# Scan of a hybrid encoder: small heads' products with 64 moved columns written as two products on separate column halves of the array

**Profile.** How to read it: one execution, slowest core, us unless ns; L and a number is a source line. 1 busy time by engine, 2 the same in 40 slices (tenths; PEclk the granted TensorE clock), 3 DMA queues, 4 the chain that set the end, 5 groups by cost and what they waited for, 6 DMA issues and landing times. The chain is left out here.

```text
span 4321.9 us, 61238 instructions
## 1 busy us (share of the span) xinstructions
PE 4093.2 (95%) x24576; PEld 3545.0 (82%) x24576; DVE 2215.2 (51%) x3183; ACT 1370.7 (32%) x2213; POOL 1152.9 (27%) x640
## 2 busy tenths in 40 slices
PE   7999886999999998899999999789998899999999
PEld 6888765999999997788888888678886788888887
DVE  5643366666666666643333333566663333333334
ACT  4321364444444443421111111434543311111112
POOL 1121264333333432411111111223331211111113
PEclk8999877999999998999999999799999999999999
DMA  4231594111111113311111111300003211111112
GB/s 128 77 98 63 153 306 161 60 59 51 63 50 60 55 40 132 109 47 39 39 36 34 36 39 39 108 10 7 4 1 114 77 39 39 39 39 39 39 39 97
DMA packets 205554, 288.00 MB, mean 67 GB/s; under 512 B 31216, under 2 KB 148272, under 8 KB 205376
## 3 DMA queue, kind: packets, MB, share of 16 engines
q1 hardware_dynamic: 205376, 285.50, 20.1%
HBM read 207.47 MB, written 77.99 MB: 66 GB/s over the span
## 5 line engine op out<-in xcount | busy, mean ns | idle before, releaser
L846 DVE TENSOR_TENSOR top_acc<-top_acc,ffn_down 128x512 f32<-128x512 f32 x600 | 412.2, 687 | 358.6 <-PE ffn_down L111 357.9
L109 PE MATMUL ffn_up<-hT_ffn_high,ffn_w_high 128*128 128x512 f32 (+1 forms) x1536 | 544.3, 354 | 4.9 <-DVE hT_ffn_low L808 4.9
L111 PE MATMUL ffn_up<-hT_ffn_high,ffn_w_low 128*128 128x512 f32 (+1 forms) x1536 | 544.0, 354 | 0.0
L110 PE MATMUL ffn_up<-hT_ffn_low,ffn_w_high 128*128 128x512 f32 (+1 forms) x1536 | 543.9, 354 | 0.0
L109 PE MATMUL ffn_down<-ffn_w_high,ffn_f_high 128*128 128x512 f32 x1280 | 498.6, 390 | 0.0
L110 PE MATMUL ffn_down<-ffn_w_low,ffn_f_high 128*128 128x512 f32 x1280 | 498.3, 389 | 0.0
L111 PE MATMUL ffn_down<-ffn_w_high,ffn_f_low 128*128 128x512 f32 x1280 | 497.9, 389 | 0.0
L835 DVE TENSOR_TENSOR ffn_square<-ffn_relu 128x512 f32<-128x512 f32 (+1 forms) x192 | 146.8, 765 | 640.9 <-ACT ffn_relu L761 640.9
L791 POOL TENSOR_TENSOR ffn_w_low<-up_w_raw,ffn_w_high 128x2048 fp32r<-128x2048 f32 x32 | 147.5, 4610 | 734.1 <-ACT ffn_w_high L767 721.3
L109 PEld LDWEIGHTS ffn_up<-hT_ffn_high,ffn_w_high 128*128 128x128 f32 x1536 | 290.7, 189 | 46.5 <-issue 5.5
L794 POOL TENSOR_TENSOR ffn_w_low<-up_w_raw,ffn_w_high 128x2048 fp32r<-128x2048 f32 x32 | 147.0, 4595 | 671.9 <-ACT ffn_w_high L753 671.9
(11 more groups left out here) (477 smaller groups left out, 8918.6 us busy)
## 6 DMA issues: line engine op xcount, KB each, us to landing
up_w_raw<-in_w_ff SPq DMA_DIRECT2D x64, 1024.0 KB, 5.5
s_tm_both<-prepare_tb SPq DMA_DIRECT2D x20, 512.0 KB, 7.0
s_fm_dir<-prepare_fd SPq DMA_DIRECT2D x20, 512.0 KB, 5.9
scan_tb<-s_tm_both SPq DMA_DIRECT2D x20, 512.0 KB, 3.8
scan_fb<-s_fm_both SPq DMA_DIRECT2D x20, 512.0 KB, 4.7
scan_fd<-s_fm_dir SPq DMA_DIRECT2D x20, 512.0 KB, 5.0
up_w_raw<-s_x SPq DMA_DIRECT2D x20, 512.0 KB, 4.8
top_acc<-in_w_in_even SPq DMA_DIRECT2D x18, 512.0 KB, 5.3
```

The lines of the kernel that those rows point to most:

```text
L109: pe.matmul(out, stationary[0], moving[0], start=start, stop=False)
L110: pe.matmul(out, stationary[0], moving[1], start=False, stop=False)
L111: return pe.matmul(out, stationary[1], moving[0], start=False, stop=stop)
L846: dve.tensor_tensor(a, a, out_of(u), ALU.add).then_inc(added, 1)
```

**Timings so far.**

| | before |
|---|---|
| time, median of 3 runs | 4326.65 us (4324.95 to 4332.65) |
| the profiled execution's own time | 4323.73 us |
| its span | 4321.9 us |
| PE busy | 4093.2 us (95%) |
| PEld busy (weight loads, beside PE) | 3545.0 us (82%) |
| DVE / ACT / POOL busy | 2215.2 / 1370.7 / 1152.9 us |
| mean granted TensorE clock | 0.964 |
| scan's products, first to last start | 691 to 1672 us |

**Task.**

```
RWKV_HEADS, RWKV_N = 8, 64

def step(S, inp):
    r_t, w_t, k_t, v_t, a_t, b_t = inp
    Sa = jnp.einsum('bhvk,bhk->bhv', S, a_t)
    S = S * w_t[:, :, None, :] + Sa[..., None] * b_t[:, :, None, :] + v_t[..., None] * k_t[:, :, None, :]
    return S, jnp.einsum('bhvk,bhk->bhv', S, r_t)
...
_, o = lax.scan(step, jnp.zeros((B, H, N, N), jnp.float32), xs, reverse=reverse)
```

**Change tried.** Every product of `right`, `solve` and `outs` is issued twice: once with the first 64 columns of the stationary tile, writing PSUM partitions 0 to 63, and once with the last 64, writing partitions 64 to 127. This holds for the products with the state too, which move 128 columns. In `outs` the update of the state is also cut by head: each head's 64 stationary columns meet only its own 64 moved columns, so a pair of heads fills 64 columns of the bank and not 128, and VectorE adds it to the state in two additions of 64 partitions instead of one of 128. The chain's count of VectorE's links per turn goes from 36 to 40.

```diff
--- before.py
+++ after.py
@@ -1333,7 +1333,7 @@
     X_UNITS = UNITS - RQ
     SUM_CONSTS, SHIFT_CONSTS, CONSTS, CLEARED = 16 * 3, 16 * 4, 16 * 6, 12
     DVE_TILES = 7
-    PER_DVE, DVE_BEFORE = 36, 11
+    PER_DVE, DVE_BEFORE = 40, 11
     HALF = P // 2
     LOWER, UPPER = slice(0, HALF), slice(HALF, P)
 
@@ -1675,43 +1675,51 @@
                                          start=True, stop=True)
                     last.then_inc(s["g_state"], 1)
 
+            def by_halves(out, stationary, moving, start, stop):
+
+                for part in (LOWER, UPPER):
+                    last = pe.matmul(out[part], stationary[:, part], moving, start=start, stop=stop)
+                return last
+
+            def slot_of(g, h):
+                return ps[:, g + 2, h * RN:(h + 1) * RN]
+
             def right(i, g):
                 d, half = direction[g], g % 2
                 for pair in range(2):
-                    pe.matmul(pair_slots(g + 2, pair), AR[d][:, 2 * half + pair, 0, :], S_r[d][:, 2 * half + pair, :, :],
+                    by_halves(pair_slots(g + 2, pair), AR[d][:, 2 * half + pair, 0, :], S_r[d][:, 2 * half + pair, :, :],
                               start=True, stop=False)
                     for h in (pair, 2 + pair):
                         head = head_of(half, h)
-                        last = pe.matmul(ps[:, g + 2, h * RN:(h + 1) * RN], A_v[g][:, h, :],
-                                         tb[d][:, 2, head * RN:(head + 1) * RN], start=False, stop=(h == 2 + pair))
+                        last = by_halves(slot_of(g, h), A_v[g][:, h, :], tb[d][:, 2, head * RN:(head + 1) * RN],
+                                         start=False, stop=(h == 2 + pair))
                 last.then_inc(s["right"], 1)
 
             def solve(i, g):
                 pe.wait_ge(s["right_out"], 4 * i + g - 1)
                 for h in range(GR):
-                    last = pe.matmul(ps[:, g + 2, h * RN:(h + 1) * RN], XT[g][:, h, :], R[g][:, h, :], start=True, stop=True)
+                    last = by_halves(slot_of(g, h), XT[g][:, h, :], R[g][:, h, :], start=True, stop=True)
                 last.then_inc(s["solved"], 1)
 
             def outs(i, g):
                 d, half = direction[g], g % 2
                 pe.wait_ge(s["u"], 4 * i + g - 1)
                 for pair in range(2):
-                    pe.matmul(pair_slots(g + 2, pair), AR[d][:, 2 * half + pair, 1, :], S_r[d][:, 2 * half + pair, :, :],
+                    by_halves(pair_slots(g + 2, pair), AR[d][:, 2 * half + pair, 1, :], S_r[d][:, 2 * half + pair, :, :],
                               start=True, stop=False)
                     for h in (pair, 2 + pair):
                         head = head_of(half, h)
-                        o = ps[:, g + 2, h * RN:(h + 1) * RN]
-                        pe.matmul(o, A_o[g][:, h, :], U[g][:, h, :], start=False, stop=False)
-                        pe.matmul(o, A_ov[g][:, h, :], tb[d][:, 2, head * RN:(head + 1) * RN], start=False,
-                                  stop=(h == 2 + pair))
+                        by_halves(slot_of(g, h), A_o[g][:, h, :], U[g][:, h, :], start=False, stop=False)
+                        by_halves(slot_of(g, h), A_ov[g][:, h, :], tb[d][:, 2, head * RN:(head + 1) * RN],
+                                  start=False, stop=(h == 2 + pair))
                 for pair in range(2):
                     k = 2 * half + pair
-                    o = ps[:, g + 2, 256 + pair * P:256 + (pair + 1) * P].rearrange("p (a n) -> p a n", a=2)
-                    pe.matmul(o, BK[d][:, 0, k * P:(k + 1) * P], U[g].rearrange("p (a b) n -> p b a n", a=2)[:, pair, :, :],
-                              start=True, stop=False)
-                    last = pe.matmul(o, BK[d][:, 1, k * P:(k + 1) * P],
-                                     tb[d][:, 2, k * P:(k + 1) * P].rearrange("p (a n) -> p a n", a=2),
-                                     start=False, stop=True)
+                    for part, moving in enumerate((U[g], tb[d][:, 2, k * P:(k + 1) * P])):
+                        for a, rows in enumerate((LOWER, UPPER)):
+                            of_head = moving[:, 2 * a + pair, :] if part == 0 else moving[:, rows]
+                            last = pe.matmul(ps[rows, g + 2, 256 + pair * RN:256 + (pair + 1) * RN],
+                                             BK[d][:, part, k * P + a * RN:k * P + (a + 1) * RN], of_head,
+                                             start=(part == 0), stop=(part == 1))
                 last.then_inc(s["outs"], 1)
 
             def one_turn(i, more):
@@ -2193,7 +2201,9 @@
                 o = out[:, bass.ds(tile(d, i), 1), GW + half * 4 * RN:GW + (half + 1) * 4 * RN].rearrange(
                     "p o (b a n) -> p (o a) b n", a=2, n=RN)
                 state = S_r[d][:, 2 * half:2 * half + 2, :, :].rearrange("p k a n -> p (k a) n")
-                link(dve.tensor_tensor(state, state, heads(ps[:, g + 2, 256:512], RN), ALU.add))
+                for a, rows in enumerate((LOWER, UPPER)):
+                    of_head = S_r[d][rows, 2 * half:2 * half + 2, a, :]
+                    link(dve.tensor_tensor(of_head, of_head, heads(ps[rows, g + 2, 256:384], RN), ALU.add))
                 dve.tensor_tensor(o, o, ps[:, g + 2, 0:4 * RN].rearrange("p (a b n) -> p a b n", a=2, n=RN),
                                   ALU.add).then_inc(s["outs_used"], 1)
                 link(dve.tensor_tensor(state, state, bc(rest[d][:, 2 * half:2 * half + 2, :].rearrange("p k a -> p (k a)"), RN),
```

**Estimate beforehand.** The prediction took TensorE to bound the kernel where the change acts. A gain of 86 us, less 12 us for mode changes and 13 us for waits, left 61 us: 4266 us, range 4240 to 4306 us.

**Outcome.** Change in run time: -1.3%.

| | before | after |
|---|---|---|
| time, median | 4326.47 us (4324.95 to 4332.65, 4 runs) | 4270.68 us (4264.9 to 4273.33, 4 runs) |
| ratio to before, 95% interval | | 0.9867 (0.9849 to 0.9884) |
| profiled execution, its span | 4323.73, 4321.9 us | 4272.87, 4270.9 us |
| mean granted clock | 0.964 | 0.963 |

The account below looks back on a forecast made before the run.

Parts of the forecast that it names:

- That the halves run side by side though they share all rows: In right, solve and outs: column halves overlap like the last level's 64 by 64 products, 0.115 us a small product, not 0.22.
- strongest risk: Halves sharing all 128 rows run one after the other; products with the state double, 35 us; time 4374 us.
- The gross gain: Per turn, 64 small products in right, solve, outs plus 16 of the state's update: 80 x 0.107 = 8.6 us; 86 us over 10 turns.
- Products with the state at no change: The 16 products a turn with the state still move 128 columns and keep their 0.22 us.
- Changes of the array's mode: TensorE changes between whole array and halves six times a turn, 0.2 us lost each, 12 us in all.
- Waits that come out: ScalarE's copies and VectorE's joins, hidden before: wide heads' levels in between and last outs wait perhaps 1.3 us a turn, 13 us.
- The sum: Over the 10 turns: 86 - 12 - 13 = 61 us saved, giving 4266 us.

**Why the prediction was right.**

**Main cause.** In the scan, TensorE is busy without a gap, and a float32 product with 64 moved columns held it as long as one with 128, 0.22 us. Written as two products on the two column halves of the array, which run side by side, it holds it for 0.115 us. When the same half products were issued one half after the other, half a product alone took 0.115 us, and the whole kernel 4338.8 us, 11 us above the kernel before that ran beside it (4327.75) and 68 us above the changed one. So the gain comes from two halves at work at once, and not from the smaller load alone. Both are needed: a product on the whole array took 0.22 us with 64 or with 128 moved columns, half a product took 0.115 us with 64 and 0.22 us with 128. That agrees with the reading that the load of 128 stationary columns held the small product, and it says why a product with the state, which moves 128 columns in each half, gained nothing. By the Trainium skill, TensorEngine Tiling (Array Packing), Key Properties, different tiles can load and multiply in parallel; the trace agrees, with starts 0.01 us apart in the last level's products and two halves in the time of one.

**That the halves run side by side though they share all rows.** The prediction took this from 64 by 64 products that differ in rows too, and named the opposite as its strongest risk, with 4374 us. It held.

**The gross gain.** Predicted 80 products x 0.107 us = 8.6 us a turn. The pace measured is the one assumed. Undoing the 16 products of the state's update alone cost 4 x (2.51 - 1.99) us in their blocks, less 4 x 0.1 us behind them, 1.7 us a turn, and 16 x 0.107 = 1.7 us is what had been counted.

**Products with the state at no change.** Right: moving 128 columns in each half, they still start 0.22 us apart.

**Changes of the array's mode, counted as 0.2 us for each of six round trips a turn.** A round trip is the change from products on the whole array to products on column halves and back. This term was too small. With the products with the state put back on the whole array, one more round trip stood in each group, and the group took 0.80 us where it had taken 0.45. The same 0.35 us is in the changed kernel around an outs: the whole-array block ahead of it lasts 0.98 us where it lasted 0.89, the outs 1.99 us where its products' pace gives 1.82, and the block behind it 0.99 us for 0.89 (1.09 where another outs follows it). Six of these are 2.1 us a turn, and over nine turns 19 us, where 12 us had been set down in all. The Trainium skill, TensorEngine Tiling (Array Packing), Key Properties, says that a change of tiling mode drains TensorE; the trace agrees in that each change costs time, 0.35 us for there and back.

**Waits that come out, counted as 1.3 us a turn.** This was somewhat too much: 0.8 us is lost to VectorE at the sums for the next turn, 6.9 us in nine turns. One place was right, the last outs. The other was not: the wide heads' levels in between brought no new wait in the view of waits, and the level between the two solves takes 1.16 us in the usual turn, hardly more than the 1.09 us of the same level between two outs. Moving the last outs forward on VectorE removed the wait at the sums and brought one of 12.6 us a few products later; the time was 4272.5 us, no faster. Two of the multiplications that then followed took 1.64 and 1.52 us beside GpSimd's products, where they had taken 0.69 us each.

**The sum.** Per turn 8.6 - 2.1 - 0.8 = 5.7 us, and 5.6 us is what the traces show, where 8.6 - 1.2 - 1.3 = 6.1 us was forecast. Two terms missed in opposite directions, 0.9 us too little for the changes of mode and 0.5 us too much for the waits, so part of the closeness is luck. The last turn, which has hardly any changes of mode and no such wait, gave 8.7 us. The scan is 9 x 5.6 + 8.7 = 59 us shorter, forecast 61; the time fell 55.8 us, to 4270.7 us, forecast 4266. The few microseconds between the scan and the total are not explained by the change as far as these runs tell: the scan began at 690.4 us in the one trace of the kernel before and between 694.2 and 701.2 us in the five traces of changed kernels, behind a stage heavy with transfers, and executions of the kernel before differ by 17 us among themselves. Whether the longer program has a share in that was not tried.

**What to carry to other kernels.**

Where TensorE bounds and a product moves no more columns than half its stationary tile has, look at the distance between starts: if it is the same as for a product with twice the moved columns, splitting the stationary tile into column halves, issued alternately, can halve it. Alternate the halves product by product, and put into halves also those products between them that gain nothing, for each round trip of the mode cost 0.35 us here, more than the 0.107 us that one small product gave. Then look for the engine that comes next: a cut of the output by halves also cuts the additions that read it, and narrower additions did not cost half.

**What the runs showed of the hardware.**

- TensorE does not start its records strictly in the order of the program when they lie on different column halves: at a change from one half to the other, a record of the second half started at 910.39 us, ahead of older records of the first at 910.44, 910.50 and 910.56 us. The Trainium skill, TensorE: Matmul & The Clock Gate, Part 3, describes matmuls as strictly first in, first out; in these starts, as the trace records them, that does not hold across two column halves, and the measurement decides. This overlap is the main reason why the kernel with one half after the other lost 68 us and not the 115 us expected.
- A round trip between the whole array and column halves cost 0.35 us, spread over the block ahead (0.09 us), the halves' block and the block behind (0.10 us or more), so that no single gap shows it.
- VectorE's addition of 64 partitions by 128 took 0.29 us, and of 128 partitions by 256 0.42 us: a quarter of the data for 0.7 of the time.
- VectorE's float32 multiplications of 128 by 512 that prepare the next turn took 0.68 to 0.69 us while GpSimd was idle, and up to 1.64 us where GpSimd's product of the same size was already running when they began. In the same traces its additions that read PSUM kept their 0.42 us beside GpSimd (918.58 us in the changed kernel). So moving work on VectorE can change its length.
